# Attention scores from stacked high and low parts of q and k, in a two-layer hybrid attention encoder

## The diff under test

The projection now cuts each transposed q and k tile into a float32r high part (ScalarE) and the rest (VectorE), and stores both in DRAM; the plain form is stored for the sample tile alone. Attend loads q and k per head, three sets in turn, with the parts stacked along the contraction rows: in A and C k as (high, rest) against q twice, as (high, high) and (rest, rest); in B, whose maps have 32 rows, all four products in one matmul. The score pass computes bias as the minimum of the negated scores, with the sink as its start in A; the row's own cumulative gate in C is left out, as it cancels. The eight prompt tiles of a head collect in one PSUM bank and are scaled and taken out by one VectorE instruction. Sample rows are scaled by ScalarE after their second transpose, which goes through the transpose banks. The probability tile has two buffers instead of three.

```diff
 (project)
-                sp.wait_ge(taken_qk, m + 1)
-                sp.dma_start(dst, tT[:, m % 4, ...]).then_inc(qk_stored[m % 4], 16)
+                sp.wait_ge(high_qk, m + 1)
+                sp.dma_start(t["qkT_hi"][rows_, cols]..., t_hi[:, m % 2, ...]).then_inc(qk_stored[m % 2], 16)
+                sp.wait_ge(low_qk, m + 1)
+                sp.dma_start(t["qkT_lo"][rows_, cols]..., t_lo[:, m % 2, ...]).then_inc(qk_stored[m % 2], 16)
...
-                    pe.wait_ge(taken_qk, m - 1)
+                    pe.wait_ge(low_qk, m - 1)
...
-                act.activation(tT[:, m % 4, 0:n], turn[:, m % 2, 0:n], ACT.Copy).then_inc(taken_qk, 1)
+                split_hi(act, t_hi[:, m % 2, 0:n], turn[:, m % 2, 0:n]).then_inc(high_qk, 1)
...
+            def cut_turned(m):
...
+                split_lo(dve, t_lo[:, m % 2, 0:n], turn[:, m % 2, 0:n], t_hi[:, m % 2, 0:n]).then_inc(low_qk, 1)
 (attend: loads)
+            def load_qk(hh):
+                g, h, b = groups[hh // 2], hh % 2, hh % SETS
+                if hh >= SETS:
+                    sp.wait_ge(scored, jobs_to[(hh - SETS + 1) * T])
+                if g.kind == "B":
+                    for r, (of_k, of_q) in enumerate(((hi, hi), (lo, hi), (hi, lo), (lo, lo))):
+                        own = slice(r * D, (r + 1) * D)
+                        for x, src, row in ((0, of_k, g.k_row + 2 * h * D), (1, of_q, g.q_row(2 * h))):
+                            sp.dma_start(qk[own, b, x:4:2, :].bitcast(F32), src[row:row + 2 * D, :]...).then_inc(sem, 16)
+                else:
+                    for x, row, parts in ((0, g.k_row + h * D, (hi, lo)), (1, g.q_row(h), (hi, hi)), (2, g.q_row(h), (lo, lo))):
+                        for r in range(2):
+                            sp.dma_start(qk[r * D:(r + 1) * D, b, x, :].bitcast(F32), parts[r][row:row + D, :]).then_inc(sem, 16)
...
             for g in groups:
                 if g.index + 1 < NG:
                     load_past(groups[g.index + 1])
+                for hh in (2 * g.index + 3, 2 * g.index + 4):
+                    if hh < NH:
+                        load_qk(hh)
                 if g.index + 2 < NG:
                     load_front(groups[g.index + 2])
 (attend: scores)
-                    out, q = S[:, job % 2, :], qT[:, b, m, i * P:(i + 1) * P]
+                    kk = qk[:, b, 2 * r, :] if g.kind == "B" else qk[:, b, 0, :]
+                    qs = [qk[:, b, 2 * r + 1, tok]] if g.kind == "B" else [qk[:, b, 1, tok], qk[:, b, 2, tok]]
...
-                            last = pe.matmul(out[:, c:c + w], q, kT[:, b, k0 + c:k0 + c + w], start=True,
-                                             stop=not (g.kind == "C" and c + w == n))
+                            for x, q in enumerate(qs):
+                                last = pe.matmul(out[:, c:c + w], q, kk[:, k0 + c:k0 + c + w], start=(x == 0),
+                                                 stop=(x == len(qs) - 1 and not masked_end))
 (attend: maximum)
-                    dve.tensor_tensor_reduce(s[...], S[...], extra_row, 1.0, -3e38, ALU.add, ALU.max, mx[:, one]).then_inc(biased, 1)
-                    dve.wait_ge(biased, job + 1)
-                    (A: max with sink, negate; B: negate; C: add own gate, subtract)
+                    dve.tensor_tensor_reduce(s[...], S[...], extra_row, -1.0, lowest, ALU.add, ALU.min,
+                                             bias[:, job:job + 1]).then_inc(biased, 1)
 (attend: results)
-                    dve.tensor_scalar(dst, O[:, u % 2, 0:HEAD], inv[:, a:a + 1], None, ALU.mult).then_inc(taken_out, 1)
+                if i != TP - 1:
+                    return
+                dve.tensor_tensor(mixn[:, g.index % 2, 0:TP, h * HEAD:(h + 1) * HEAD],
+                                  O[:, u // T % 2, :].rearrange("p (i d) -> p i d", d=HEAD),
+                                  inv[:, span_of(u)].unsqueeze(2).broadcast_to([P, TP, HEAD]), ALU.mult).then_inc(taken_out, 1)
```

More of the change, by code:

```diff
@@ L142, in build @@
              "lam": sb("lam", [P, 1])}
+        for part in ("hi", "lo"):
+            t["qkT_" + part] = nc.dram_tensor("scratch_qkT_" + part, (1792, TOK), F32).ap()
         setup(nc, t, k)
@@ L478, in project @@
         ph.sem(n) for n in ("scaled_q", "f_sum", "f_abs", "f_exp", "f_ln", "f_out", "f_stored", "rolled"))
-    turned_qk, taken_qk = ph.sem("turned_qk"), ph.sem("taken_qk")
-    qk_stored = [ph.sem(f"qk_stored{i}") for i in range(4)]
+    turned_qk, high_qk, low_qk, new_qk = (ph.sem(n) for n in ("turned_qk", "high_qk", "low_qk", "new_qk"))
+    qk_stored = [ph.sem(f"qk_stored{i}") for i in range(2)]
+    new_stored = ph.sem("new_stored")
     work = [(b, i) for b in range(len(IN_BLOCKS)) for i in range(T)]
@@ L494, in project @@
     order = [sum(bool(NORMED[v[0]]) for v in work[:u]) for u in range(NW)]
+    new_to = [sum(work[v][1] == TP for v in normed_units[:m]) for m in range(len(normed_units) + 1)]
     def splits_at(u):
@@ L559, in _ @@
                     gates.store(sp)
-            for m in range(4):
-                sp.wait_ge(qk_stored[m], 16 * len(range(m, len(normed_units), 4)))
+            for m in range(2):
+                sp.wait_ge(qk_stored[m], 32 * len(range(m, len(normed_units), 2)))
+            sp.wait_ge(new_stored, 16 * new_to[-1])
             for u in range(NW - 4, NW):
@@ L625, in take_turned @@
                 act.wait_ge(turned_qk, m + 1)
-                if m >= 4:
-                    act.wait_ge(qk_stored[m % 4], 16 * (m // 4))
-                act.activation(tT[:, m % 4, 0:n], turn[:, m % 2, 0:n], ACT.Copy).then_inc(taken_qk, 1)
+                if m >= 2:
+                    act.wait_ge(qk_stored[m % 2], 32 * (m // 2))
+                split_hi(act, t_hi[:, m % 2, 0:n], turn[:, m % 2, 0:n]).then_inc(high_qk, 1)
+                if i == TP:
+                    act.wait_ge(norm.turned, T)
+                    if new_to[m]:
+                        act.wait_ge(new_stored, 16 * new_to[m])
+                    act.activation(t_new[:, 0:n], turn[:, m % 2, 0:n], ACT.Copy).then_inc(new_qk, 1)
             def unit(u):
@@ L725, in finish_rows @@
                 dve.tensor_tensor(view, view, rstd[:, m % 2, 0:heads].unsqueeze(2).broadcast_to([P, heads, width]), ALU.mult).then_inc(made, 1)
+            def cut_turned(m):
+                b, i = work[normed_units[m]]
+                n = NORMED[b][1] * NORMED[b][2]
+                dve.wait_ge(high_qk, m + 1)
+                if i == TP:
+                    dve.wait_ge(new_qk, new_to[m + 1])
+                if m >= 2:
+                    dve.wait_ge(qk_stored[m % 2], 32 * (m // 2))
+                split_lo(dve, t_lo[:, m % 2, 0:n], turn[:, m % 2, 0:n], t_hi[:, m % 2, 0:n]).then_inc(low_qk, 1)
             norm.dve_start(dve)
@@ L742, in _ @@
                     finish_rows(i - LEAD - 2)
+                if i >= LEAD + 3 and NORMED[work[i - LEAD - 3][0]]:
+                    cut_turned(order[i - LEAD - 3])
             for u in range(T, NW + 1):
@@ L748, in _ @@
                 finish_rows(u - 1)
+                if u < NW and NORMED[work[u - 2][0]]:
+                    cut_turned(order[u - 2])
                 if u == GATES:
@@ L810, in attend @@
     NG, UG = len(groups), 2 * T
-    qT = ph.sb("qT", [P, 2, 4, TOK])
-    kT, vn, mixn = ph.sb("kT", [P, 2, TOK]), ph.sb("vn", [P, 2, T, P]), ph.sb("mixn", [P, 2, T, P])
+    NH = 2 * NG
+    SETS = 3
+    qk = ph.sb("qk", [P, SETS, 4, TOK], F32R)
+    vn, mixn = ph.sb("vn", [P, 2, T, P]), ph.sb("mixn", [P, 2, T, P])
     kp, vp, kpT = ph.sb("kp", [P, 2 * DEC_BATCH, P]), ph.sb("vp", [P, 2, DEC_BATCH, P]), ph.sb("kpT", [P, 2 * DEC_BATCH * P])
@@ L824, in attend @@
     NJ = jobs_to[-1]
-    mx, bias, total, inv, esink = (ph.sb(n, [P, NJ]) for n in ("mx", "bias", "total", "inv", "esink"))
+    bias, total, inv, esink = (ph.sb(n, [P, NJ]) for n in ("bias", "total", "inv", "esink"))
     coef = ph.sb("coef", [P, NU])
-    sink = ph.sb("sink", [P, A_HEADS])
+    sink, neg_sink = ph.sb("sink", [P, A_HEADS]), ph.sb("neg_sink", [P, A_HEADS])
     mask_f, mask_s = ph.sb("mask_f", [P, P]), ph.sb("mask_s", [P, P])
@@ L833, in attend @@
     S, TR, O = ph.ps("S", [P, 2, SEQ]), ph.ps("TR", [P, 2, 512]), ph.ps("O", [P, 2, 512])
-    qk_in, v_in, q_zeroed = ([ph.sem(f"{n}{i}") for i in range(2)] for n in ("qk_in", "v_in", "q_zeroed"))
+    qk_in = [ph.sem(f"qk_in{i}") for i in range(SETS)]
+    add_in, v_in = ([ph.sem(f"{n}{i}") for i in range(2)] for n in ("add_in", "v_in"))
     kp_in, vp_in, qpast_zeroed, qpast_in, const_in = (
         ph.sem(n) for n in ("kp_in", "vp_in", "qpast_zeroed", "qpast_in", "const_in"))
[L838 to L841, removed]
+    prepared, masked, scored, biased, exped, sink_ready, inv_ready, weighed = (
+        ph.sem(n) for n in ("prepared", "masked", "scored", "biased", "exped", "sink_ready", "inv_ready", "weighed"))
+    turned, evacuated, multiplied, taken_out = (
+        ph.sem(n) for n in ("turned", "evacuated", "multiplied", "taken_out"))
```

(146 more changed lines are left out.)

77 lines of the change are left out of this document (31 added, 46 removed).

## What the kernel has to compute

```python
def swa_attend(...):       # A: 6 heads of 64, window of own and 2 earlier chunks, sinks
    s = einsum('bqkgd,bskd->bkgqs', qg, k) * HEAD_DIM ** -0.5 + rel_bias
    m = maximum(s.max(-1), sink); e = exp(s - m)
    p = e / (e.sum(-1) + exp(sink - m)); o = p @ v
def diff_attend(...):      # B: 4 heads, two maps of 32 each, dense chunk-causal
    p = softmax(where(mask, q @ k * B_DIM ** -0.5 + rel_bias, NEG_INF))
    w = p[:, :, 0] - lam * p[:, :, 1]
    o = rms_norm(w @ v, subln) * (1.0 - lam_init)
def fox_attend(...):       # C: 6 heads of 64, dense causal
    s = q @ k * HEAD_DIM ** -0.5 + (cum_q - cum_k)
    o = softmax(where(mask, s, NEG_INF)) @ v
```

## Where the time went without the edit

| what | value |
|---|---|
| median of 3 runs | 3514.25 us (3512.14 to 3515.47) |
| profiled execution, span | 3514.1 us |
| TensorE matmul busy | 3223.0 us (92%) |
| TensorE weight load busy | 2884.4 us (82%) |
| VectorE busy | 1718.7 us (49%) |
| ScalarE busy | 1076.7 us (31%) |
| GpSimd busy | 54.3 us (2%) |
| mean granted TensorE clock | 0.967 |
| moved by DMA | 274.96 MB, mean 78 GB/s |
| first layer: A biases / B biases / C biases written by VectorE, us from start | 424.9-507.6 / 508.5-646.9 / 649.9-816.0 |

### Its profile

The page is one execution under the profiler, slowest core; times in us unless marked ns, Lnnn a source line. Parts: engine busy times, 40 slices in busy tenths (PEclk is TensorE's granted clock), DMA queues, the critical chain, the costliest instruction groups (busy, mean ns, idle before and its releaser), DMA issues. The chain is left out here.

```text
span 3514.1 us, 50348 instructions
## 1 busy us (share of the span) xinstructions
PE 3223.0 (92%) x18146; PEld 2884.4 (82%) x18146; DVE 1718.7 (49%) x4094; ACT 1076.7 (31%) x2321; POOL 54.3 (2%) x32
## 2 busy tenths in 40 slices
PE   0699899998899999999969997999898999999999
PEld 0589777786789999999958896777777999999998
DVE  0444378643244544545445445785434454454454
ACT  1332276553221111111123225665423111111111
POOL 0000010000000000000000001010000000000000
PEclk9899999998999999999989998999998999999999
DMA  7244544333021111111024445525132111111111
GB/s 170 79 138 133 161 122 106 88 82 116 18 66 36 41 49 36 53 37 36 24 92 124 132 136 138 131 69 137 35 94 59 44 36 54 36 36 54 36 36 60
DMA packets 368396, 274.96 MB, mean 78 GB/s; under 512 B 128546, under 2 KB 336366, under 8 KB 368186
## 3 DMA queue, kind: packets, MB, share of 16 engines
q1 hardware_dynamic: 368218, 272.70, 27.5%
HBM read 195.84 MB, written 78.62 MB: 78 GB/s over the span
## 5 line engine op out<-in xcount | busy, mean ns | idle before, releaser
L1515 DVE TENSOR_TENSOR x<-x,ffn_down 128x512 f32<-128x512 f32 x792 | 509.4, 683 | 0.0
L1537 DVE TENSOR_TENSOR ffn_xn<-ffn_xn,ffn_up 128x384 f32<-128x384 f32 x132 | 73.1, 554 | 758.1 <-ACT ffn_xn L1482 758.1
L418 PE MATMUL ffn_up<-ffn_h_hi,ffn_hi_g 128*128 128x384 f32 x1056 | 360.3, 341 | 15.2 <-DVE ffn_h_lo L243 10.5
L419 PE MATMUL ffn_up<-ffn_h_lo,ffn_hi_g 128*128 128x384 f32 x1056 | 359.7, 341 | 0.0
L420 PE MATMUL ffn_up<-ffn_h_hi,ffn_lo_g 128*128 128x384 f32 x1056 | 359.4, 340 | 0.0
L418 PE MATMUL ffn_up<-ffn_h_hi,ffn_hi_u 128*128 128x384 f32 x1056 | 355.2, 336 | 3.2 <-DVE ffn_lo_u L243 3.2
L420 PE MATMUL ffn_up<-ffn_h_hi,ffn_lo_u 128*128 128x384 f32 x1056 | 354.8, 336 | 0.0
L419 PE MATMUL ffn_up<-ffn_h_lo,ffn_hi_u 128*128 128x384 f32 x1056 | 354.8, 336 | 0.0
L991 PE MATMUL att_S<-att_kT,att_qT 128*128 128x512 f32 (+3 forms) x864 | 322.9, 490 | 33.1 <-DMA att_qT<-scratch_qkT 25.9
L1482 ACT ACTIVATE ffn_xn<-ffn_up 128x384 f32<-128x384 f32 x132 | 64.9, 491 | 861.1 <-PE ffn_up L420 861.1
L418 PE MATMUL prj_acc<-prj_w_hi,prj_h_hi 128*128 128x384 f32 (+2 forms) x864 | 318.8, 369 | 0.0
(11 more groups left out here) (173 smaller groups left out, 5352.5 us busy)
## 6 DMA issues: line engine op xcount, KB each, us to landing
ffn_raw_g<-in_w_gate SPq DMA_DIRECT2D x44, 512.0 KB, 4.0
ffn_raw_u<-in_w_up SPq DMA_DIRECT2D x44, 512.0 KB, 5.1
ffn_raw_d<-in_w_down SPq DMA_DIRECT2D x44, 512.0 KB, 5.1
scratch_qkv<-prj_nat SPq DMA_DIRECT2D x72, 192.0 KB, 1.9
prj_w_raw<-in_w_in SPq DMA_DIRECT2D x64, 192.0 KB, 2.6
scratch_qkv<-prj_nat SPq DMA_DIRECT2D x36, 256.0 KB, 2.1
att_kT<-scratch_qkT SPq DMA_DIRECT2D x16, 576.0 KB
att_vn<-scratch_qkv SPq DMA_DIRECT2D x16, 576.0 KB, 8.4
```

The source lines that it names most:

```text
L418: pe.matmul(out, l_hi, r_hi, start=first, stop=False)
L419: pe.matmul(out, l_hi, r_lo, start=False, stop=False)
L1515: dve.tensor_tensor(x, x, down[:, (q * ND + n) % 4, :], ALU.add).then_inc(added, 1)
L1537: dve.tensor_tensor(a32[:, b, :], sg[:, b, :], up[:, b, 1, 0:384], ALU.mult).then_inc(gated, 1)
```

## Expected

TensorE was taken to set the pace in B and C, VectorE becoming B's limit. Savings of 38 us per layer, 76 in all, against 8 of cost: 3514 - 76 + 8 = 3446 us, between 3405 and 3495.

## On the chip

The kernel needs nearly the same time, 0.43% less.

| what | before | after |
|---|---|---|
| median | 3513.78 us (4 runs, 3512.14 to 3515.47) | 3499.18 us (4 runs, 3494.49 to 3501.17) |
| ratio | | 0.9957, 95% interval 0.9943 to 0.9971 |
| profiled span | 3514.1 us | 3498.1 us |
| mean granted TensorE clock | 0.967 | 0.945 |
| TensorE / VectorE busy | 3223.0 / 1718.7 us | 3143.7 / 1592.4 us |

The kernel is 14.6 us faster, where 68 were forecast. TensorE is busy 79 us less and VectorE 126 us less; little of that became time.

The account below looks back on a forecast made before the run.

Parts of the forecast that it names:

- A: Attention stretch, run once per layer, with idle time on TensorE and VectorE: no time gained.
- C: Attention stretch paced by TensorE, busy 195 of 200 us: its 10 us saved per layer should come back as time.
- B: Attention stretch paced by TensorE, VectorE close behind and then the limit: 112 us, a saving of 28 per layer.
- In A the third load of a pair of heads, which comes late: nothing gained there.: Attention's A stretch: the pair's third load arrives late, so no gain was counted against the savings elsewhere.
- A leaves TensorE and VectorE idle time: Attention's A stretch: both engines were read as having idle time, so TensorE set the pace only in B and C.
- The rival: Loads set A's pace: 7.1 MB more per layer at 142 GB/s, 50 us per layer, 3546 us; chance of slower 0.08.
- the price of a pair of stacked pieces: Scores in A and C: two stacked pieces of 0.39 us replace one fp32 piece of 1.02 us, saving 0.24 us.
- 45 forecast: Scores in B: one stacked piece replaces each fp32 piece; with the shorter pieces 45 us of TensorE time saved per layer.
- about 21 forecast: VectorE in B: negations, small take-outs and sample-row scaling go, four wide take-outs come; from 111 to about 90 us.
- the step from three evenly loaded engines to 112 us: Attention's B stretch: with waits between three evenly loaded engines it takes 112 us, a saving of 28.
- The projection and the start were forecast at +3 us per layer: Projection: the cut of the turned tiles and the doubled stores cost some 3 us per layer.

## Review

### Why the forecast was right in direction and wrong in size

The main cause: the load of q and k for the second head of each pair sat in the DMA queue behind a wait that had nothing to do with it. Issued ahead of that wait, with every byte still moved, the kernel takes 3453.6 us instead of 3499.2: 45.6 of the 53 us by which the forecast of 3446 missed. Leaving ten of sixteen loads out altogether gives 3455.7, no better. Not all of the difference is the load's: of the 49.5 us between the two profiles, over both layers, some 39 lie in A and B, and about 9 in the projection, whose code is the same in both.

Step by step, for the first layer (us; the start is the time from the projection's last product to the first bias of the attention):

| stretch | before | after | load moved forward | forecast change |
|---|---|---|---|---|
| last product of the projection at | 406.8 | 413.9 | 408.5 | +3 |
| start of the attention | 17.8 | 21.5 | 21.3 | none named |
| A | 83.4 | 93.4 | 77.4 | 0 |
| B | 140.4 | 127.9 | 123.3 | -28 |
| C | 167.6 | 149.9 | 150.1 | -10 |

- "In A the third load of a pair of heads, which comes late: nothing gained there." This is the step that failed. The lateness was seen and priced at nothing lost. It cost 16 us in A against the early load (13.5 in the second layer). Only 11.9 us of that is visible as TensorE waiting for q and k in the trace. TensorE's own instructions also took 8.7 us more, because its granted clock was 0.78 in A instead of 0.90; of the idle time 7.3 us went, as other waits came in, 3.7 us of them for small loads of q. The clock has two levels, 1.2 and 2.4 GHz. Behind each of the two waits, of 5.0 and 6.9 us, TensorE ran 12 to 13 us at 0.50, the lower level, and a group of four matmul records took 0.95 us there instead of 0.56. The Trainium skill, "TensorE: Matmul & The Clock Gate", the section on the HAM clock gate, calls the throttled state the default that activity releases; by that rule idle time slows the matmuls that follow it, and the trace agrees: 0.96 ahead of the first wait, 0.50 behind it.
- The forecast also held that A leaves TensorE and VectorE idle time. The stretch it read, 395 to 480 us, begins some 30 us ahead of the first bias and so takes in the wait at the attention's start. Cut at the biases, TensorE was busy 78.3 of A's 83.4 us before the change: TensorE had little slack to hide a late load in.
- The rival, that the extra 7.1 MB per layer would set A's pace by their bytes and make the kernel slower, named the right part and, for A, the wrong mechanism. With the load moved forward A moved 240 GB/s where before the change it moved 154, and took 77.4 us instead of 83.4. The DMA engines had the room that was read from their share, but no more: it went from 0.61 to 1.04. With ten loads left out A took 74.6 us.
- C was forecast at -10 and gave -17.7. TensorE did set its pace (busy 144.1 of 149.9 us); the price of a pair of stacked pieces was too high. The forecast took 2 x 0.39 us from the feed-forward; in C a pair took 24.3 / 36 = 0.68 us, against 38.0 / 36 = 1.06 for the fp32 piece. All score matmuls of C:

```profile
L991 PE MATMUL att_S<-att_kT,att_qT 128*128 128x512 f32 (+3 forms) x144 | 57.6, 509 | 0.0
```

```profile
L1034 PE MATMUL att_S<-att_qk 128*128 128x512 f32 (+3 forms) x144 | 37.8, 371 | 0.0
```

  The first row is before the change, the second after: 19.8 us saved, of which the time shows 17.7.
- B was forecast at -28 and gave -12.5, or -17.1 with the load moved forward. The terms were near: TensorE's scores fell by 37.5 us (69.6 to 32.1; 45 forecast) and VectorE's work by 21.9 (117.9 to 96.0; about 21 forecast). But TensorE's busy time fell by 25.0 only (134.1 to 109.1): the clock in B went from 1.00 to 0.87, and the products of probabilities and values, for one, took 38.3 us instead of 33.2 for the same 266 records. What failed is the step from three evenly loaded engines to 112 us; it had no term for the loads. With the load moved forward B takes 123.3 us. Of its first 15.4 us TensorE is busy 6.2 and VectorE 4.6: TensorE waits 8.5 us for the past k, which it did not do before the change, and runs the next 7.2 us at a clock of 0.50. The wait and half of that stretch are 12 us: an estimate from these rows, which puts most of the missing 11 us at B's start. Whether the bytes or the order in the queue make the past k late there, no run tested; nor was the cost of the lower clock in the rest of B separated. In the wide tiles, those with the most keys, VectorE is busy 98% of the time, in other parts of B TensorE is near its limit (an eighth of B had 14.75 of 15.4 us), and the shares of the whole stretch hide both. With 14.4 us of VectorE's work taken out as well, B fell by only 3 us: in the last eighth of B TensorE (14.6 of 15.1 us) and ScalarE (14.1) stood right behind, and the wait at its start stayed.
- The projection and the start were forecast at +3 us per layer and cost about 7 and 3.7 in the first, 10.9 and 4.3 in the second. (Twice 3 is 6, where the forecast's sum has 8; 2 us of it have no source.) With the second store left out (the cut on VectorE kept) the kernel fell by about 14 us, from 0.9957 to 0.9916 of the kernel before, and the projection was back; with the cut left out and both stores kept it stayed at 3495 us, 0.9948. So the stores cost it, not the cut. The start is longer because VectorE waits for the last of the small constants, which queue behind the first loads (after, then before):

```profile
DVE att_neg_sink L1215 <- DMA att_keep<-in_c_lam: 19.2, 1, 19.2
DVE att_neg_lam L1156 <- DMA att_keep<-in_c_lam: 15.7, 1, 15.7
```

That the kernel with the early load lands 8 us from the forecast is partly luck: A and C gave more than forecast, B, the projection and the start less.

### What to carry to other kernels

When a change splits one load into several in an in-order DMA queue, read for each new load which waits stand ahead of it in program order, and place it where its own buffer comes free; a wait for another buffer in front of it can cost more than the bytes do. Price a TensorE stall above its visible length: here each of two waits of 5 to 7 us was followed by 12 to 13 us of work at the lower clock. Read a stretch from where its work begins, or a wait ahead of it passes for slack. Where three engines are evenly loaded, shares over a whole stretch don't say what it will take; read its start, its wide and its narrow tiles apart.

### What the runs showed of the hardware that was not expected

- Idle time on TensorE came back as slower work: 11.9 us of waiting in A went with 8.7 us more busy time for the same instructions (clock 0.78 against 0.90). Behind a wait of 5.0 us the granted clock was 0.50 over the next 13.0 us and a group of four records took 0.95 us, where it took 0.56 at 0.96.
- Two stacked float32r pieces accumulated into one bank, one after the other on the same k, took 0.68 us for 512 columns in C, 0.34 each, where 0.39 us each had been measured in the feed-forward.
- The projection's stores grew by 9.2 MB per layer (96.97 MB written in all instead of 78.62, two layers), and the projection took some 7 us longer in the first, though the DMA engines were busy only 0.48 of the time from 100 to 370 us. With the second store left out (80.46 MB written) it was back.
